# Moving the output stage's loads from SyncE's queue to ScalarE's, in pieces, and spreading the weight loads of a hybrid encoder block

## The chip, the cores and the metric

One Trainium2 chip, all 8 of its cores. Each core computes one of the 8 sequences of the batch, with its own copy of the weights, and the cores exchange nothing. The metric is the device time in microseconds of the slowest core; a profile shows one execution, on whichever core was slowest in it.

## What is computed

One layer and a final norm, for x of (8, 4096, 1024) in float32:

```
h = rmsnorm(x, norm_g)
q, k, v, z_a, lr_f, lr_b, b_gate, c_gate, h_c, z_c = split(h @ w_in)      # 1024 -> 7200 columns
# (A) 4 heads, dk 128, dv 256: chunked gated linear attention, forward and backward
o   = gla(q, k, v, decay(lr_f)) + flip(gla(flip(q), flip(k), flip(v), decay(lr_b), strict))
y_a = rmsnorm_per_head(o) * gla_norm_g * silu(z_a)
# (B) gated centred convolution of width 3, 1024 channels
y_c = b_gate * conv3(c_gate * h_c) * silu(z_c)
out = rmsnorm(x + concat(y_a, y_c) @ w_out, final_g)
```

## The kernel before

Everything is written out by hand: each engine has its own program, and semaphores tie them together. A "tile" is 128 tokens (32 of them), a "group" 512 tokens (8 of them). Work goes by beats.

- **Beats 0 to 31.** Tiles of x come in on SyncE's queue (SP), are normed and transposed into `hT` (SBUF, bf16, 8 chunks of 128 features). TensorE (PE) runs two of the convolution's four projections (`PARTS`, L334) per beat.
- **Per head h = 0 to 3, first half, 32 beats:** q, k, v and z projections (L399, L416, L433), scan in one direction.
- **Per head, second half, 32 beats:** scores, scan in the other direction, the head's output. For h < 3 PE also runs two conv parts per beat. The head's output goes through `ytok` to the DRAM scratch `yT_scratch`, which the conv's output `yc` also fills: 16 chunks of 128 channels by 4096 tokens.
- **Second half of h = 3, the output stage.** Beat i computes tile i of the last head and, in the same beat, tile i of the output projection. `out_main(t)` (L516 on) multiplies chunks 8 to 15 and 0 to 5 by `wo` (2 x 14 matmuls, L528). `out_finish(t)` (L538), one beat later, adds chunks 6 and 7, which are the last head's own output of that tile: SP turns `ytok` into `yt_c(.., 6, 8)` with one DMA transpose per tile (`y4_tr`, L1353). DVE adds x (`resid`, L968), ACT takes the sum of squares (`rms_out`, L736 to L740), DVE scales (`final`, L980), POOL stores the tile (`out_store`, L1205).

The 14 chunks of a group come back from `yT_scratch` by `yt_load(gq)`, two DMAs (L1362: 8 chunks, 1024 KB; L1363: 6 chunks, 768 KB) into one of two buffers inside `hT`. It is issued by SP at beat 0 (group 1) and at beats 5, 9, ... 25 (groups 2 to 7); it waits only for `out_main` to be done with the group two before. Group 0 is loaded from ACT's queue at beat 25 of the first half (L781, L782). `x4_load(t)` (L1370, 512 KB of x) is issued by SP too, two tiles ahead, behind `y4_tr` of the beat. `t2_load` (L1330, 128 KB) and `k2_tr` (L1318, a transpose per four beats) are also on SP.

PE waits at `out_main` of a group's first tile for the group's loads:

```
if t % 4 == 0:
    e.wait_ge(s_y4[(t // 4) % 2], 32 * (t // 8 + 1))
```

and at `out_finish(t)` for the tile's transpose (`s_yq`).

Weights are loaded by POOL, which casts them from f32 in the DMA: `load_conv_part` (L1092, 512 KB read), four parts at once at the end of a channel block (`load_conv`, called in `yc_out`); `load_head` (L1097, L1100, L1103: q 512 KB, k 512 KB, v and z 2048 KB) at beat 4 for head 0 and at beat 1 of the second half for the next one; the eight conv rows of `wo` (`wo_t(8..15)`) four at beat 3 and four at beat 7 of head 3's first half.

Of the kernel before, what the change touches and what calls it, by code (L numbers as in the profile page):

```python
# [131 lines left out]
def build():  # L132
# [17 lines left out]
    with ExitStack() as st:  # L150
# [84 lines left out]

        x4 = [sb("x4_%d" % i, [128, D], F32) for i in range(3)]
        r4 = [sb("r4_%d" % i, [128, D], F32) for i in range(3)]
        fg = sb("fg", [128, D], F32)
# [59 lines left out]
        s_fg = sem("fg_loaded")  # L298
        s_y4 = [sem("yt_loaded%d" % i) for i in range(2)]
# [9 lines left out]
        with nc.Block() as block:  # L309
            @block.tensor  # L310
            def _(e):
# [107 lines left out]
                def vz(h, i):  # L419
                    n = n1(h, i)  # L420
                    bank = 5 - i % 2
                    if i == 0:
                        e.wait_ge(s_whvz, 16 * (h + 1))
# [196 lines left out]
            def _(e):  # L620
# [120 lines left out]

                out_junk = conv_rest[:, 0:512].bitcast(BF16)
# [20 lines left out]
                for h in range(NH):  # L763
                    for i in range(NT):
# [11 lines left out]
                        if h == 3 and i == 25:  # L776
                            for k in range(2):
                                e.wait_ge(s_yst[k], 16 * 24)
                                e.wait_ge(s_ycst[k], 16 * NU // 2)
                            e.wait_ge(s_vz, 3 * NT + 24)  # L780
                            e.dma_start(out=yt_c(0, 8, 16), in_=yT_v[:, 8:16, 0:512]).then_inc(s_y4[0], 16)  # L781
                            e.dma_start(out=yt_c(0, 0, 6), in_=yT_v[:, 0:6, 0:512]).then_inc(s_y4[0], 16)  # L782
# [301 lines left out]
            def _(e):  # L1084
# [4 lines left out]
                def load_conv_part(c, p):  # L1089
                    if c >= 2:  # L1090
                        e.wait_ge(s_pc[p], (15, 16)[c % 2] if c < 4 else 16 + 8 * (c - 3))
                    e.dma_start(out=wc[c % 2][p][:], in_=wcv_d[c, p]).then_inc(s_wc[c % 2][p], 16)  # L1092

                def load_head(h):
                    if h:
                        e.wait_ge(s_q, NG * h)
                    e.dma_start(out=whq[:], in_=whq_d[h]).then_inc(s_whq, 16)  # L1097
                    if h:
                        e.wait_ge(s_k, NG * h)
                    e.dma_start(out=whk[:], in_=whk_d[h]).then_inc(s_whk, 16)  # L1100
                    if h:
                        e.wait_ge(s_vz, NT * h)
                    e.dma_start(out=whvz[:], in_=whvz_d[h]).then_inc(s_whvz, 16)  # L1103
# [36 lines left out]
                def yc_out(u, p):  # L1140
# [13 lines left out]
                    if g == NG - 1 and c + 2 < KC and u >= 14:  # L1154
                        load_conv(c + 2)
# [50 lines left out]

                e.memset(stat4[:], 0.0).then_inc(s_pad, 1)
# [38 lines left out]
                for h in range(NH):  # L1246
                    for i in range(NT):
# [12 lines left out]
                        if h == 3 and jj == 3 and G < 2:  # L1260

                            e.wait_ge(s_vz, 3 * NT + 4 * (G + 1))
                            for c in range(12 - 4 * G, 16 - 4 * G):
                                e.dma_start(out=wo_t(c), in_=wo_d[c]).then_inc(s_wo[c - 8], 16)
                        if h == 3 and 12 <= i < 24 and (i - 12) % 3 < 2:
                            wo_scale((i - 12) // 3 * 2 + (i - 12) % 3)
                    for i in range(NT):
# [3 lines left out]
                        if i == 1 and h < 3:  # L1271
                            load_head(h + 1)
# [15 lines left out]
            def _(e):  # L1288
# [67 lines left out]
                def yt_load(gq):  # L1356
                    if gq == 1:
                        e.wait_ge(s_vz, 4 * NT)
                    else:
                        e.wait_ge(s_main, 4 * (gq - 1))  # L1360
                    tok = slice(gq * 512, (gq + 1) * 512)
                    e.dma_start(out=yt_c(gq, 8, 16), in_=yT_v[:, 8:16, tok]).then_inc(s_y4[gq % 2], 16)  # L1362
# [114 lines left out]
```

## Time and profile before

| | us |
|---|---|
| median of 3 runs | 1186.15 |
| lowest and highest | 1181.73, 1187.71 |
| the profiled execution, its own time | 1187.18 |
| its span (core 1, the slowest) | 1185.6 |
| spans of the 8 cores | 1170.7 to 1185.6 |
| PE busy | 1136.1 (96%) |
| DVE, ACT, POOL busy | 738.0, 696.0, 460.0 |

The span is from the first to the last instruction of the core; the execution's own time is 1.6 us longer. A busy time counts an engine as busy while any of its instructions runs. A landing is the time from a DMA's issue to its last semaphore increment. Times inside the rows below count from the span's start.

### The profile page before, as it was taken

The numbers are of one execution on the slowest core, as the hardware profiler recorded it, in microseconds if no ns is written. First come the engines' busy times: TensorE is split into PE (matmuls) and PEld (weight loads), VectorE is DVE, ScalarE is ACT, GpSimd is POOL, SyncE is SP. The second block draws the span as 40 slices with busy tenths as digits, with TensorE's granted clock in tenths as the row PEclk, the third lists the DMA queues.
The fourth block names the chain that finished last, engine by engine and source line by source line (L and its number), as shares of the span: only waits on it lengthen the run. The fifth ranks groups of instructions, "written<-read, shape, count | busy, mean of one in ns | idle before, by whom it ended". The sixth has DMA issues, their size and how long they took to land.

```text
span 1185.6 us, 25356 instructions; the slowest of 8 cores (1170.7 to 1185.6 us)
## 1 busy us (share of the span) xinstructions
PE 1136.1 (96%) x5940; PEld 550.4 (46%) x5940; DVE 738.0 (62%) x1298; ACT 696.0 (59%) x1805; POOL 460.0 (39%) x760
## 2 busy tenths in 40 slices
PE   5999999999999999999999999999999999999897
PEld 3445444445554444555544445554444444444443
DVE  4676666656677766677776657667766444443444
ACT  5667667755566777555667765656677433333232
POOL 4555553443443444444434343343566211111111
PEclk9999999999999999999999999999999999999999
DMA  9864052153462312536314243433365877777783
GB/s 225 196 180 147 23 85 72 54 116 90 93 124 61 82 59 76 105 93 121 86 47 93 59 107 85 95 90 68 79 164 169 238 207 222 223 209 178 224 230 114
DMA packets 148479, 147.90 MB, mean 125 GB/s; under 512 B 71600, under 2 KB 120880, under 8 KB 147824
## 3 DMA queue, kind: packets, MB, share of 16 engines
q1 hardware_dynamic: 134192, 110.82, 34.0%
q0 software_dynamic: 12320, 33.63, 13.8%
q10 hardware_dynamic: 1824, 1.84, 0.5%
q8 instruction: 55, 0.90, 0.3%
q14 instruction: 88, 0.72, 0.2%
HBM read 101.87 MB, written 46.14 MB: 125 GB/s over the span
## 4 chain that ended last, share of the span: by engine, by line
PE 64%; ACT 11%; issue 10%; DMA 8%; DVE 6%; DVEq 1%; ACTq 0%; POOL 0%; SPq 0%; POOLq 0%
PE pb L334 34%; PE pb L528 12%; PE pb L433 5%; DMA hT<-ytok 5%; PE pb L538 2%; DMA wc<-wcv 2%; ACT cumb L684 1%; DVE qb L881 1%; ACT v L693 1%; PE pb L399 1%; DVE kf L890 1%; PE pb L505 1%; ACT spb L667 1%; PE pb L507 1%; PE pb L510 1%
## 5 line engine op out<-in xcount | busy, mean ns | idle before, releaser
L334 PE MATMUL pb<-hT,wc 128*128 128x512 bf16 x2040 | 472.8, 379 | 5.3 <-DMA wc<-wcv 2.9
L334 PEld LDWEIGHTS pb<-hT,wc 128*128 128x128 bf16 x2040 | 196.9, 98 | 214.4 <-issue 11.3
L433 PE MATMUL pb<-whvz_sb,hT 128*128 128x512 bf16 x1024 | 239.0, 379 | 0.0
L528 PE MATMUL pb<-hT 128*128 128x512 bf16 x896 | 207.2, 383 | 0.1
L1187 POOL TENSOR_SCALAR s2c<-s,Dall 128x256 bf16<-128x256 f32 x124 | 64.2, 518 | 233.0 <-DVE s L919 231.5
L1149 POOL TENSOR_TENSOR yc<-t,bz 128x512 bf16<-128x512 f32 (+2 forms) x64 | 81.3, 1271 | 176.1 <-DVE t L851 176.1
L433 PEld LDWEIGHTS pb<-whvz_sb,hT 128*128 128x128 bf16 x1024 | 98.9, 98 | 107.0 <-issue 0.6
L528 PEld LDWEIGHTS pb<-hT 128*128 128x128 bf16 x896 | 88.4, 99 | 101.5 <-issue 4.9
L919 DVE SCALAR_TENSOR_TENSOR s<-s,Dall,pb 128x256 f32<-128x256 f32 x240 | 113.8, 474 | 30.8 <-POOL sst L1176 19.4
L710 ACT ACTIVATE attm<-pb 128x128 bf16<-128x128 f32 x128 | 35.4, 277 | 145.7 <-PE pb L483 138.6
L1193 POOL TENSOR_TENSOR zc<-zc,sgz 128x512 f32<-128x512 f32 x64 | 89.9, 1404 | 63.7 <-ACT sgz L703 63.5
L736 ACT ACTIVATE conv_rest<-r 128x1024 bf16<-128x1024 f32 x31 | 32.8, 1057 | 127.3 <-DVE r L968 127.3
L1176 POOL TENSOR_SCALAR sst<-s,Dall 128x256 bf16<-128x256 f32 x124 | 61.9, 500 | 115.9 <-DVE s L919 96.4
L935 DVE CAST_PREDICATED attm<-maskp,pb 128x128 bf16<-128x128 uint16 x128 | 37.1, 290 | 105.6 <-ACT attm L710 103.0
L909 DVE COPY zc<-pb 128x256 f32<-128x256 f32 x128 | 53.8, 420 | 61.7 <-ACT sgz L697 59.1
L957 DVE SCALAR_TENSOR_TENSOR ytok<-pb,stat,t2i 128x256 bf16<-128x256 f32 x112 | 53.9, 482 | 60.3 <-ACT stat L631 60.3
L693 ACT ACTIVATE v<-pb 128x256 bf16<-128x256 f32 x128 | 48.3, 377 | 72.5 <-PE pb L433 72.3
L827 DVE TENSOR_TENSOR bz<-pb,sg 128x512 f32<-128x512 f32 x64 | 44.3, 692 | 57.7 <-ACT sg L646 57.7
L859 DVE TENSOR_TENSOR_SCAN cumf<-rm,spf 128x512 f32<-128x512 f32 x32 | 39.3, 1229 | 36.9 <-ACT spf L665 36.8
L399 PE MATMUL pb<-hT,whq_sb 128*128 128x512 bf16 x256 | 60.5, 379 | 0.7 <-DVE u L834 0.7
L416 PE MATMUL pb<-hT,whk_sb 128*128 128x512 bf16 x256 | 60.5, 379 | 0.4 <-DVE bz L838 0.4
L968 DVE TENSOR_TENSOR r<-pb,x 128x512 f32<-128x512 f32 x64 | 41.2, 686 | 26.1 <-PE pb L538 26.1
(120 smaller groups left out, 1736.2 us busy)
## 6 DMA issues: line engine op xcount, KB each, us to landing
xt<-x SPq DMA_DIRECT2D x32, 512.0 KB, 5.9
x<-x SPq DMA_DIRECT2D x32, 512.0 KB, 5.1
out<-r POOLq DMA_DIRECT2D x31, 512.0 KB, 5.3
t_scratch<-zc SPq DMA_DIRECT2D x56, 256.0 KB, 2.2
t2i<-t_scratch SPq DMA_DIRECT2D x112, 128.0 KB, 2.6
wc<-wcv POOLq DMA_DIRECT2D x32, 256.0 KB, 7.3
hT<-yT_scratch SPq DMA_DIRECT2D x7, 1024.0 KB, 7.3
yT_scratch<-yc SPq DMA_DIRECT2D x48, 128.0 KB, 2.8
```

Of the source, the lines that this page charges most:

```text
L334: ins = e.matmul(pb[p][:, :], lhsT=wc[c % 2][p][:, k, :], rhs=h_grp(g, k), start=(k == 0), stop=(k == KC - 1))
L399: ins = e.matmul(pb[bank][:, :], lhsT=whq[:, k, :], rhs=h_grp(g, k), start=(k == 0), stop=(k == KC - 1))
L416: ins = e.matmul(pb[bank][:, :], lhsT=whk[:, k, :], rhs=h_grp(g, k), start=(k == 0), stop=(k == KC - 1))
L433: ins = e.matmul(pb[bank][:, :], lhsT=h_blk(n, k), rhs=whvz[:, k, :], start=(k == 0), stop=(k == KC - 1))
L528: ins = e.matmul(pb[bank][:, :], lhsT=yt_c(t // 4, c, c + 1)[:, 0, (t % 4) * 128:(t % 4 + 1) * 128], rhs=wo_t(c)[:, half * 512:(half + 1) ...
L693: e.activation(out=v[:, n, :], in_=pb[bank][:, 0:256], func=AF.Copy).then_inc(s_v, 1)
L919: e.scalar_tensor_tensor(out=s32[s % 3][:], in0=s32[(s - 1) % 3][:], scalar=decay, in1=pb[7][:, 0:256], op0=ALU.mult, op1=ALU.add).then_in ...
L957: e.scalar_tensor_tensor(out=o, in0=pb[obank(h, i)][:, 0:256].rearrange("p (j t) -> p j t", j=2), scalar=stat_cols(NT + a)[2], in1=t2.rear ...
L1149: e.tensor_tensor(out=yc[u % 2][:, lo:hi], in0=tt1[:, lo:hi], in1=bzt[u % 2][:, lo:hi], op=ALU.mult).then_inc(s_yc, 1)
L1176: e.tensor_scalar(out=sst[:, m, :], in0=s32[s % 3][:], scalar1=Dall[:, h % 2, n:n + 1], scalar2=1.0, op0=ALU.mult, op1=ALU.mult).then_inc( ...
L1187: e.tensor_scalar(out=s2c[i % 2][:], in0=s32[s % 3][:], scalar1=Dall[:, 1 - h % 2, n:n + 1], scalar2=1.0, op0=ALU.mult, op1=ALU.mult).then ...
L1193: e.tensor_tensor(out=zc[P % 3][:], in0=zc[P % 3][:], in1=sgz[P % 2][:], op=ALU.mult).then_inc(s_t2z, 1)
```

## The change

Four things move. The arithmetic, its tiles and its order on PE and DVE stay.

1. **Output stage.** `yt_load` of groups 1 to 7 and `x4_load` of tiles 3 to 31 go from SP to ACT, behind `rms_out(i - 1)` of beat i. A group comes in four DMAs (4, 4, 3 and 3 chunks: 512, 512, 384 and 384 KB): the first two in the beat in which both DMAs were issued before (0, 5, 9, ... 25), the other two a beat later. PE waits for all four (64 instead of 32).
2. **Group 0** goes from ACT's queue to POOL's, one piece per beat at beats 25 to 28 of head 3's first half. `x4_load(0..2)` go from beats 29 to 31 to beats 22 to 24 of that half, and `fg` (the final norm's gains) from the output stage to beat 3 of that half; `fg` is allocated ahead of `x4` and `r4` for that.
3. **Head weights.** q, k and four quarters of v/z are loaded at beats 6, 8, ... 16 (head 0) and at beats 4, 7, ... 19 of the second half (the next heads).
4. **Conv weights** of blocks 3 to 7 one part per unit of two beats, block 2 as before; the eight `wo` rows one per beat at beats 4 to 11.

```diff
@@ PE, out_main
                     if t % 4 == 0:
-                        e.wait_ge(s_y4[(t // 4) % 2], 32 * (t // 8 + 1))
+                        if t == 0:
+                            e.wait_ge(s_y40, 64)
+                        else:
+                            e.wait_ge(s_y4[(t // 4) % 2], 64 * (t // 8 + (t // 4) % 2))
@@ ACT
+                def yt_load(gq, part):
+                    if gq == 1:
...
+                    else:
+                        e.wait_ge(s_main, 4 * (gq - 1))
+                    c0, c1 = ((8, 12), (12, 16), (0, 3), (3, 6))[part]
+                    e.dma_start(out=yt_c(gq, c0, c1), in_=yT_v[:, c0:c1, gq * 512:(gq + 1) * 512]).then_inc(s_y4[gq % 2], 16)
+
+                def x4_load(t):
+                    e.wait_ge(s_r, 2 * (t - 2))
+                    e.dma_start(out=x4[t % 3][:], in_=x_d[t * 128:(t + 1) * 128, :]).then_inc(s_x4[t % 3], 16)
...
-                        if h == 3 and i == 25:
...
-                            e.dma_start(out=yt_c(0, 8, 16), in_=yT_v[:, 8:16, 0:512]).then_inc(s_y4[0], 16)
-                            e.dma_start(out=yt_c(0, 0, 6), in_=yT_v[:, 0:6, 0:512]).then_inc(s_y4[0], 16)
...
                             rms_o(h, i)
                             if i:
                                 rms_out(i - 1)
+                            if 1 <= i < NT - 2:
+                                x4_load(i + 2)
+                            if i < 2:
+                                yt_load(1, 2 * i)
+                                yt_load(1, 2 * i + 1)
+                            elif i % 4 in (1, 2) and 5 <= i < 28:
+                                yt_load(i // 4 + 1, 2 * (i % 4) - 2)
+                                yt_load(i // 4 + 1, 2 * (i % 4) - 1)
@@ POOL
-                def load_head(h):
+                def load_head(h, part):
...
+                        ks = slice(2 * part - 4, 2 * part - 2)
+                        e.dma_start(out=whvz[:, ks, :], in_=whvz_d[h][:, ks, :]).then_inc(s_whvz, 16)
...
-                    if g == NG - 1 and c + 2 < KC and u >= 14:
-                        load_conv(c + 2)
+                    if u == 14:
+                        load_conv(2)
+                    for part in range(4):
+
+                        if u >= 15 and (u - part) % 8 == 7 and u - part < NU - 16:
+                            load_conv_part((u - part + 9) // 8, part)
...
-                        load_head(0)
+                    if 6 <= b <= 16 and b % 2 == 0:
+                        load_head(0, b // 2 - 3)
...
+                        if h == 3 and 25 <= i < 29:
+                            yt_load(0, i - 25)
...
-                        if i == 1 and h < 3:
-                            load_head(h + 1)
+                        if h < 3 and i % 3 == 1 and 4 <= i < 22:
+                            load_head(h + 1, i // 3 - 1)
@@ SP
-                        if h == 3 and i >= 29:
-                            x4_load(i - 29)
+                        if h == 3 and i == 3:
+                            e.wait_ge(s_pc[B], NU)
+                            e.dma_start(out=fg[:], in_=fg_d.partition_broadcast(128)).then_inc(s_fg, 16)
+                        if h == 3 and 22 <= i < 25:
+                            x4_load(i - 22)
...
-                        if h == 3 and i == 0:
-                            yt_load(1)
-                            e.dma_start(out=fg[:], in_=fg_d.partition_broadcast(128)).then_inc(s_fg, 16)
-                        if h == 3 and i % 4 == 1 and 1 < i < 28:
-                            yt_load(i // 4 + 1)
-                        if h == 3 and 1 <= i < NT - 2:
-                            x4_load(i + 2)
```

SP before, in the output stage, from beat 8 to beat 10: `hT<-ytok` is the tile's transpose, `hT<-yT_scratch` the group's load, `x_2<-x` a tile of x, `t2i` and `k_1` small ones.

```order
L1353 DMA_TRANSPOSE hT<-ytok 128x2x128
L1370 DMA x_1<-x 128x1024
L1330 DMA t2i<-t_scratch 128x256
L1353 DMA_TRANSPOSE hT<-ytok 128x2x128
L1362 DMA hT<-yT_scratch 128x8x512
L1363 DMA hT<-yT_scratch 128x6x512
L1370 DMA x_2<-x 128x1024
L1330 DMA t2i<-t_scratch 128x256
```

SP now, in the same place:

```order
L1395 DMA_TRANSPOSE hT<-ytok 128x2x128
L1372 DMA t2i<-t_scratch 128x256
L1395 DMA_TRANSPOSE hT<-ytok 128x2x128
L1360 DMA_TRANSPOSE k_0<-kf 128x4x128
L1372 DMA t2i<-t_scratch 128x256
```

Only transposes and the small `t2i` loads are left on SP. ACT before, one beat of the output stage (beat 6, with `rms_o` at L627 to L631):

```order
L710 ACTIVATE attm<-pb 128x128
L627 ACTIVATE pb,stat<-pb 128x256
L629 ACTIVATE stat<-stat 128x1
L631 ACTIVATE stat<-stat 128x1
L736 ACTIVATE conv_rest,stat<-r_2 128x1024
L738 ACTIVATE stat<-stat 128x1
L740 ACTIVATE stat<-stat 128x1
```

ACT now, the end of beat 5 and beat 6 (the same lines have moved down by five):

```order
L760 DMA x_1<-x 128x1024
L756 DMA hT<-yT_scratch 128x4x512 x2
L715 ACTIVATE attm<-pb 128x128
L632 ACTIVATE pb,stat<-pb 128x256
L634 ACTIVATE stat<-stat 128x1
L636 ACTIVATE stat<-stat 128x1
L741 ACTIVATE conv_rest,stat<-r_2 128x1024
L743 ACTIVATE stat<-stat 128x1
L745 ACTIVATE stat<-stat 128x1
L760 DMA x_2<-x 128x1024
L756 DMA hT<-yT_scratch 128x3x512 x2
L715 ACTIVATE attm<-pb 128x128
```

A beat's loads now stand behind `rms_out`, and ahead of the next `attm`. POOL now, at beats 25 to 28 of head 3's first half; `sst` is the state's cast, `zc` the product for z:

```order
L1223 TENSOR_TENSOR zc<-zc,sgz 128x512
L1244 DMA hT<-yT_scratch 128x4x512
L1206 TENSOR_SCALAR sst<-s_1,Dall 128x256
L1244 DMA hT<-yT_scratch 128x4x512
L1206 TENSOR_SCALAR sst<-s_2,Dall 128x256
L1223 TENSOR_TENSOR zc<-zc,sgz 128x512
L1244 DMA hT<-yT_scratch 128x3x512
L1206 TENSOR_SCALAR sst<-s_0,Dall 128x256
L1244 DMA hT<-yT_scratch 128x3x512
```

Group 0's last piece stands behind the cast of beat 28, where the two whole loads stood at beat 25 on ACT.

## Rows read from the trace of the kernel before

**Rows 1.** Spans of three cores, with the mean granted clock.

```profile
core 1: 1185.6 us, clock 0.995
core 3: 1170.7 us, clock 0.998
core 4: 1183.0 us, clock 0.997
```

**Rows 2.** Stretches of core 1: length, busy PE, PEld, DVE, ACT, POOL; clock, DMA share, GB/s.

```profile
160.00:925.00 765.00, 751.63 (x3837) 363.14 (x3836) 518.33 (x975) 508.79 (x1297) 344.33 (x574) 1.00 0.39 92
...
966.00:983.00 17.00, 16.35 (x84) 7.79 (x82) 7.37 (x12) 6.52 (x22) 2.07 (x4) 1.00 0.96 284
...
1074.50:1080.50 6.00, 5.91 (x23) 2.53 (x24) 1.29 (x2) 1.55 (x4) 0.00 (x0) 0.72 1.03 288
```

**Rows 3.** Whom PE of core 1 waited for: us in total, times, longest.

```profile
PE pb L320 <- DVE xn L813: 11.6, 3, 7.7
PE pb L538 <- DMA hT<-ytok: 10.8, 6, 3.0
```

**Rows 4.** Chain that ended last, output stage of core 1: start, us, what.

```profile
923.55 3.25 PE pb L528 x14
...
970.11 8.97 DMA hT<-ytok
...
1063.62 10.83 DMA hT<-ytok
...
1075.62 4.71 PE pb L528 x14
```

**Rows 5.** The same chain on core 3: out_main(0) and out_main(31), first halves.

```profile
923.74 3.25 PE pb L528 x14
...
1154.33 3.02 PE pb L528 x14
```

**Rows 6.** The same chain on core 4: its first out_main.

```profile
925.85 3.25 PE pb L528 x14
```

**Rows 7.** SP of core 1 around beats 5 and 6: start, us, line, DMA.

```profile
963.90 0.52 SPq L1362 DMA_DIRECT2D hT<-yT_scratch  x1
964.47 0.57 SPq L1363 DMA_DIRECT2D hT<-yT_scratch  x1
965.57 0.34 SPq L1370 DMA_DIRECT2D x<-x  x1
```

**Rows 8.** DMAs of core 1 from 920 to 1186: count, KB each, median landing.

```profile
out<-r POOLq DMA_DIRECT2D x31, 512.0 KB, 5.3
hT<-yT_scratch SPq DMA_DIRECT2D x7, 1024.0 KB, 7.3
hT<-yT_scratch SPq DMA_DIRECT2D x7, 768.0 KB, 12.3
hT<-ytok SPq DMA_TRANSPOSE x32, 2.4
```

**Rows 9.** The same of core 3, from 940 to 1165.

```profile
hT<-yT_scratch SPq DMA_DIRECT2D x6, 768.0 KB, 9.9
```

**Rows 10.** Landing on core 1: POOL's out store issued at 964.3, SP's x load issued at 965.6.

```profile
DMA to landing us min/median/max: 7.3/7.3/7.3
DMA to landing us min/median/max: 11.3/11.3/11.3
```

**Rows 11.** ACT of core 1: group 0's issue, then the end of rms_out(0) and the next attm.

```profile
912.42 0.60 ACTq L782 DMA_DIRECT2D hT<-yT_scratch  x1
...
937.30 0.20 ACT L740 ACTIVATE stat<-stat 128x1 f32<-128x1 f32 x1
937.99 0.28 ACT L710 ACTIVATE attm<-pb 128x128 bf16<-128x128 f32 x1 [0.49 <-PE pb L483]
```

**Rows 12.** POOL of core 1: the cast ahead of group 0's last piece; an issue.

```profile
918.65 0.48 POOL L1176 TENSOR_SCALAR sst<-s,Dall 128x256 bf16<-128x256 f32 x1
...
971.79 0.57 POOL L1205 DMA_DIRECT2D out<-r  x1 [2.17 <-DVE r L980]
```

More of the change, by code:

```diff
@@ L298, in build @@
         s_fg = sem("fg_loaded")
+        s_y40 = sem("first_yt_loaded")
         s_y4 = [sem("yt_loaded%d" % i) for i in range(2)]
@@ L422, in vz @@
                     if i == 0:
-                        e.wait_ge(s_whvz, 16 * (h + 1))
+                        e.wait_ge(s_whvz, 64 * (h + 1))
                         if h:
@@ L740, in rms_out @@
                     e.activation(out=rstd, in_=lnv, func=AF.Exp, scale=-0.5).then_inc(s_rstd4, 1)
+                def yt_load(gq, part):
+                    if gq == 1:
+                        e.wait_ge(s_vz, NT * NH)
+                        for k in range(2):
+                            e.wait_ge(s_yst[k], 16 * 24)
+                            e.wait_ge(s_ycst[k], 16 * NU // 2)
+                    else:
[5 more added lines that the diff above has]
+                    e.dma_start(out=x4[t % 3][:], in_=x_d[t * 128:(t + 1) * 128, :]).then_inc(s_x4[t % 3], 16)
                 out_junk = conv_rest[:, 0:512].bitcast(BF16)
@@ L775, in _ @@
                             z_pair(16 * h + i // 2)
-                        if h == 3 and i == 25:
[L777 to L780, printed above, removed]
-                            e.dma_start(out=yt_c(0, 8, 16), in_=yT_v[:, 8:16, 0:512]).then_inc(s_y4[0], 16)
-                            e.dma_start(out=yt_c(0, 0, 6), in_=yT_v[:, 0:6, 0:512]).then_inc(s_y4[0], 16)
                         for u, p in PARTS[b1(h, i)]:
@@ L1092, in load_conv_part @@
                     e.dma_start(out=wc[c % 2][p][:], in_=wcv_d[c, p]).then_inc(s_wc[c % 2][p], 16)
-                def load_head(h):
[L1095 to L1103, printed above, removed]
+                def load_head(h, part):
+                    if part == 0:
+                        if h:
+                            e.wait_ge(s_q, NG * h)
+                        e.dma_start(out=whq[:], in_=whq_d[h]).then_inc(s_whq, 16)
+                    elif part == 1:
+                        if h:
+                            e.wait_ge(s_k, NG * h)
+                        e.dma_start(out=whk[:], in_=whk_d[h]).then_inc(s_whk, 16)
+                    else:
+                        if h:
+                            e.wait_ge(s_vz, NT * h)
+                        ks = slice(2 * part - 4, 2 * part - 2)
+                        e.dma_start(out=whvz[:, ks, :], in_=whvz_d[h][:, ks, :]).then_inc(s_whvz, 16)
                 def x_scale(t):
@@ L1205, in out_store, with yt_load @@
                     e.dma_start(out=out_d[t * 128:(t + 1) * 128, :], in_=r4[t % 3][:]).then_inc(s_out[t % 3], 16)
+                def yt_load(gq, part):
+                    if part == 0:
+                        for k in range(2):
+                            e.wait_ge(s_yst[k], 16 * 24)
+                            e.wait_ge(s_ycst[k], 16 * NU // 2)
+                        e.wait_ge(s_vz, 3 * NT + 24)
+                    c0, c1 = ((8, 12), (12, 16), (0, 3), (3, 6))[part]
+                    e.dma_start(out=yt_c(gq, c0, c1), in_=yT_v[:, c0:c1, gq * 512:(gq + 1) * 512]).then_inc(s_y40, 16)
                 e.memset(stat4[:], 0.0).then_inc(s_pad, 1)
@@ L1259, in _ @@
                             yc_out(u, p)
[L1260 to L1264, printed above, removed]
+                        if h == 3 and 4 <= i < 12:
+                            c = i + 8 if i < 8 else i
+                            e.wait_ge(s_vz, 3 * NT + 4 * (i // 4))
+                            e.dma_start(out=wo_t(c), in_=wo_d[c]).then_inc(s_wo[c - 8], 16)
+                        if h == 3 and 25 <= i < 29:
+                            yt_load(0, i - 25)
                         if h == 3 and 12 <= i < 24 and (i - 12) % 3 < 2:
@@ L1354, in y4_tr @@
                                           in_=ytok[(t // 2) % 2][:].rearrange("p j n t -> p (j n t)")[:, (t % 2) * 256:(t % 2) * 256 + 256]).then_inc(s_yq[t % 2], 16)
[L1356 to L1362, printed above, removed]
-                    e.dma_start(out=yt_c(gq, 0, 6), in_=yT_v[:, 0:6, tok]).then_inc(s_y4[gq % 2], 16)
                 def x4_load(t):
-                    if t == 0:
-                        e.wait_ge(s_pc[B], NU)
-                    if t >= 3:
-                        e.wait_ge(s_r, 2 * (t - 2))
                     e.dma_start(out=x4[t % 3][:], in_=x_d[t * 128:(t + 1) * 128, :]).then_inc(s_x4[t % 3], 16)
```

2 lines of the change are left out of this document (1 added, 1 removed).

## The prediction
> **What bounds the kernel now.** I read the spans of the cores first, then the stretches, the waits of PE, the chain that ended last on three cores, and last the landings of the DMAs. The spans show that the eight cores, which do the same work, lie up to 15 us apart [rows 1]: something that isn't work sets the time of the longer ones. In the stretch from 160 to 925 PE of core 1 is busy 751.6 of 765 us with the clock at its full level, and the DMA engines are busy 39% [rows 2]: nothing that only moves weight loads can give much there. PE's waits hold two entries above 10 us: the first tiles of x at the start, 11.6, and the output stage's transposes, 10.8 in six waits [rows 3]. The chain on core 1 shows the second: out_main, out_main, and once per group a transpose that takes 8.97 to 10.83 us to land [rows 4], where most take 2.4 [rows 8]. SP's timeline says why: the group's 1024 and 768 KB are issued at 963.90 and 964.47, a tile of x behind them, and the transpose of the next beat at 970.11 joins the same queue [rows 4, 7]. Core 3 has the same instructions and no such step in its chain: from out_main(0) to out_main(31) 1154.33 - 923.74 = 230.6 us, **7.44 us a tile**, and 1170.7 - 923.74 = 247.0 to the end [rows 1, 5]. Core 1 needs 1185.6 - 923.55 = 262.0 [rows 1, 4]. So the disturbance costs core 1 15.1 us: 10.8 of waits, and stretches like the one behind the wait at 1074, where 14 matmuls take 4.71 us instead of 3.02 and the granted clock is 0.72 in the mean, so partly at its lower level of 1.2 GHz [rows 2, 4].
>
> The profiled execution took 1187.18, 1.6 more than its span, and 1.0 more than the median of the runs.
>
> **The floor.** If no core waited in the output stage, the slowest would be the one that enters it last. Core 4 enters at 925.85 [rows 6]; 925.85 + 247.0 = 1172.8, with 1.6 around the span **1174.4**. That is all that the change can win: 12.8 us, 1.1%.
>
> **Transposes.** SP keeps the transposes and the 128 KB loads only. A landing of about 8 us is free: in the six waits of 1.8 us in the mean the landings on the chain are 9.0 to 10.8. What a transpose costs beside a full ACT queue no row shows. Its ends: 2.4, when nothing is in the way, and 11.3, the landing of the x load issued behind the group on SP [rows 8, 10]. The nearest row is POOL's store of 512 KB, issued at 964.3 on a queue of its own, in the same traffic: 7.3, against its median of 5.3 [rows 8, 10]. A transpose has fewer bytes, so I take 4 to 6, inside the 8: the 15 us of core 1 go. The Trainium skill (DMA: Bandwidth & Descriptors, "Issuing engines are not separate DMA queues") says that DMAs of different engines interleave on the same 16 DMA engines and that issuing them from several saves only the sequencer's issue time. By that rule the transpose still lands behind the group's bytes and nothing is won; the row on POOL's store speaks half against it, since that store passed bytes issued before the x load.
>
> **ACT's own time.** rms_out(0) ends at 937.5 and the next attm starts at 937.99; issues on ACT took 0.60 for 768 KB, on SP 0.34 for x [rows 7, 11]. So x and two pieces take 0.34 + 2 x 0.6 = 1.5, the next attm comes 1.0 late, and with it that tile's transpose, in 14 of 32 beats. With 2 to 3 us left of the 8, that costs nothing; if transposes landed in 7 or more it would cost up to 1.0 each. In the other beats x alone ends before attm's inputs are there.
>
> **What becomes late next: the group's own loads.** Before, 1792 KB went out at 963.9 for out_main(8) at 923.55 + 8 x 7.44 = 983.1, 19.2 us ahead, and landed in 0.6 + 12.3 = 12.9 [rows 7, 8]. Now the last two pieces go out a beat later, and behind rms_out, 6.5 us into the beat (937.5 against out_main(1) at 923.55 + 7.44 = 931.0). From ACT's first issue in beat 5 to out_main(8) there are 3 x 7.44 - 6.5 = 15.8 us, and ACT's queue must have moved two x tiles and the group, 2816 KB. Three readings. By landings on core 1: (12.9 - 2.4) / 1792 x 2816 + 2.4 = 18.9, so 3.1 late. By those on core 3 (9.9 + 0.6 = 10.5): 15.1, in time [rows 8, 9]. By bytes: 2.88 MB, about 0.7 of stores and 0.45 of small transfers make 4.0 MB; at the 284 GB/s of the stretch 966 to 983, whose DMA engines were busy 96% [rows 2], that is 14.1 + 2.4 = 16.5, 0.7 late. Below nothing it can't go: PE doesn't wait there now. I take the middle of 0 and 3.1, **1.6 us in each of groups 2 to 7, 9.6 us**. Group 1's pieces are out by beat 1 for use in beat 4: nothing.
>
> **Group 0.** Its last piece stands behind POOL's cast at 918.65, which ends at 919.13; the issue takes 0.57 [rows 12]. A store of 512 KB on that queue lands in 5.3 from its issue [rows 8]; 384 KB behind 384 KB I take as the same. 919.2 + 5.3 = 924.5, or 925 with a full issue ahead of it, against out_main(0) at 923.55: **1.3 us**, between 0 and 3.
>
> **The rest costs nothing.** PE is full from 160 to 925 and waits on no weights there that the waits' top shows; three more issues per head of 0.57 on POOL, which is busy 344 of 765 us, are covered by that idle time, and if they weren't, each would delay one cast by 0.6. The start waits for x, whose loads come before any that is moved.
>
> **Sum.** 1174.4 + 1.3 + 9.6 = 1185.3 against the profiled 1187.2; 1.0 lower for the median: **1184**. A measurement of this kernel can tell about 0.5% from no change, 5.9 us, so faster means under 1180.2 and slower over 1192.1.
>
> **Rivals.**
> *Clean gain.* The loads land in time, as core 3's landings say, because the x tiles, with 4 KB rows, go faster than the group's, and ACT's queue gets more than its share beside POOL's. For it: core 3, and the 0.7 of the count by bytes. Against it: seven of eight cores are more disturbed than core 3 now. It gives 1174.4 + 1.3 - 1.0 = 1175 (1174 with group 0 in time). 31%.
> *The new wait is the larger one.* Place: PE at out_main(8), (12), ... (28), waiting for a group's last piece. At core 1's landings it is 3.1 each, 18.6 in all; three of the six would also be long enough to bring the 1.7 us that the chain loses in out_main behind the wait at 1074. 1174.4 + 1.3 + 18.6 + 5 - 1.0 = 1198. It decides from 2.9 us a group on (1192.1 + 1.0 - 1174.4 - 1.3 = 17.4 over six). For it: the slowest core sets the time, and core 1's landings are the longest I read; two heavy beats stand back to back. Against it: a queue that is late by 3 us has the two light beats behind them to catch up. 18%.
> *The queues don't help.* By the skill's rule above, as a mechanism here: the transposes go on landing in 9 to 11 us, core 1 keeps its 15.1, group 0 adds 1.3. 1187.2 + 1.3 - 1.0 = 1187.5. For it: the same bytes in the same engines. Against it: 7.3 against 11.3 [rows 10]. 7%.
>
> **How the numbers follow.** The forecast has 44%; with 0.7 to 2.5 us a group its own range is 1179 to 1190, of which I give 4 points to faster, 38 to the same and 2 to slower. Faster: 31 + 4 = 35%. The same: 38 + 7 = 45%. Slower: 18 + 2 = 20%. The range for 8 in 10 goes from the clean gain, 1174, to just short of the larger new wait, 1197.
>
> **What would show it.** PE's waits: the entry of out_finish on `hT<-ytok` under 2 us, the transposes' longest landing under 8. In its place an entry of out_main on `hT<-yT_scratch`: six or seven waits, 8 to 12 us, one of them about 1 us at 924. The landings of ACT's 384 KB pieces: medians 7 to 9. attm one us late in two beats of four. Spans of the eight cores closer together than now. I am wrong if out_main doesn't wait (clean gain), if its waits pass 17 us (slower), if the transposes still take 9 us (no help from the queue), or if PE's busy share between 160 and 925 moves by more than 2 us.

## The result, and the profile after

| | before | after |
|---|---|---|
| median of 21 runs each, us | 1187.71 | 1189.89 |
| ratio to before, 95% interval | | 1.0032 [1.0016, 1.0048] |
| profiled execution, us | 1187.18 | 1186.73 |
| spans of the eight cores in it, us | 1170.7 to 1185.6 | 1179.0 to 1185.2 |
| PE's waits in the output stage for transposes, slowest core | 10.8 in six | 2.0 in one |
| PE's waits there for a group's pieces | none | 7.8 in five |

The changed kernel is 0.3% slower: less than the 0.5% that the prediction set as its bound of no change, but its interval lies wholly above 1. The medians count every run, of which 8 before and 7 after were longer by 2.6% and more, the change's with a lower granted clock on one die; without these the medians are 1185.66 and 1189.13, and all ratios and mean cores below leave such runs out. The profiled execution of after lies 2.4 below the latter median, that of before 1.5 above its own, so the two profiles side by side look better for the change than the runs do.

The cores of the changed kernel, each with its mean granted clock:

```profile
core 0: 1184.0 us, clock 0.995
core 1: 1180.5 us, clock 0.997
core 2: 1184.8 us, clock 0.996
core 3: 1181.1 us, clock 0.996
core 4: 1184.4 us, clock 0.995
core 5: 1179.0 us, clock 0.998
core 6: 1181.0 us, clock 0.996
core 7: 1185.2 us, clock 0.995
```

Before, core 3 took 1170.7 and core 1 1185.6 [rows 1]. Now no core is under 1179: the spread is gone, but at the slow end. The entries of PE's waits on core 7, the slowest (us in total, times, longest), that answer to rows 3:

```profile
PE pb L321 <- DVE xn L834: 11.9, 3, 7.8
PE pb L533 <- DMA hT<-yT_scratch: 7.8, 5, 3.4
...
PE pb L543 <- DMA hT<-ytok: 2.0, 1, 2.0
```

L533 is out_main, L543 out_finish. The transposes' entry fell from 10.8 in six waits to one of 2.0, and out_main, which waited for nothing on core 1, waits five times. The chain that ended last on core 7 (start, us, what) shows three of these waits, and how the first comes about:

```profile
919.36 0.64 POOL hT L1244
920.00 0.20 issue
920.20 0.43 POOL sst L1206
920.63 6.68 DMA hT<-yT_scratch
927.31 0.35 issue
927.65 4.93 PE pb L533 x14
...
935.38 6.12 DMA hT<-ytok
941.50 0.14 issue
941.63 1.38 PE pb L543 x4
943.01 4.35 PE pb L533 x14
...
985.63 8.22 DMA hT<-yT_scratch
993.86 0.24 issue
994.10 3.18 PE pb L533 x14
```

Group 0's last piece goes out at 920.63 and lands 6.68 us later, so out_main(0) starts at 927.65; PE was free at 924.3. Tile 0's transpose lands in 6.12, 2.0 too late. Group 2's last piece, issued in beat 6 at 985.63, lands in 8.22. Behind each of the first two waits stand slow matmuls: 14 of out_main(0) take 4.93, where cores without a wait show 3.25 [rows 4, 5, 6], and 14 of out_main(1) take 4.35, where 3.02 is usual; the four of out_finish(0) take 1.38 instead of 0.86. On PE's timeline that is 1.7 us each time, beside core 3 before. The stretches of core 7 (length, busy PE, PEld, DVE, ACT, POOL; clock, DMA share, GB/s) show why:

```profile
160.00:925.00 765.00, 751.29 (x3833) 362.11 (x3831) 518.46 (x974) 508.54 (x1297) 355.69 (x587) 1.00 0.48 94
925.00:932.00 7.00, 4.34 (x13) 1.69 (x14) 0.72 (x2) 1.13 (x3) 1.74 (x2) 0.76 0.54 127
932.00:945.00 13.00, 10.99 (x52) 5.03 (x51) 3.69 (x8) 3.41 (x12) 0.95 (x2) 0.89 0.34 91
```

The granted clock was 0.76 and 0.89 there, so partly at its 1.2 GHz level, each time behind a wait of PE (3.4 and 2.0 us). Not every core pays this: out_main(0) waits 2.8 to 3.4 us on all eight, but the clock from 925 to 932 is 0.76 to 0.88 on five and 1.00 on cores 1, 5 and 6. From 160 to 925 nothing moved: 751.3 us busy, before 751.6 [rows 2]. The DMAs of core 7 from 920 to 1186 (count, KB each, median us to landing), answering to rows 8:

```profile
out<-r POOLq DMA_DIRECT2D x31, 512.0 KB, 4.3
x<-x ACTq DMA_DIRECT2D x29, 512.0 KB, 4.6
hT<-yT_scratch ACTq DMA_DIRECT2D x14, 512.0 KB, 6.8
hT<-yT_scratch ACTq DMA_DIRECT2D x14, 384.0 KB, 7.0
...
hT<-yT_scratch POOLq DMA_DIRECT2D x2, 384.0 KB, 6.3
hT<-ytok SPq DMA_TRANSPOSE x32, 3.4
```

The transposes' median is 3.4, where core 1 before had 2.4, but their longest landing, 11.3 on core 1 before (10.83 on its chain), is 6.6 on core 7 and 7.0 on core 1 now. The x loads landed in 4.6.

Why tile 0's transpose is late is an order that the change turned round. Before, SP issued that transpose ahead of group 1's load in the same beat, here on core 1:

```profile
929.32 1.15 SPq L1353 DMA_TRANSPOSE hT<-ytok  x1
930.56 0.52 SPq L1362 DMA_DIRECT2D hT<-yT_scratch  x1
```

Now ACT issues group 1's first two pieces 0.8 us before SP issues the transpose at 935.38, on core 7:

```profile
934.61 1.09 ACTq L756 DMA_DIRECT2D hT<-yT_scratch  x2
```

In the kernel before, tile 0's transpose cost no core anything; it was tile 1's, behind group 1's load, that five cores waited for (0.9 to 2.8 us). Out_main(0) waited there too, for the whole loads on ACT, but only on cores 0 and 2, for 0.3 and 1.1 us.

**The account of core 7.** Free for out_main(0) at 924.3; + 3.4 (group 0) + 247.0 (an undisturbed output stage, from rows 1 and 5) + 2.0 (tile 0's transpose) + 4.4 (four waits in groups 2 to 7) + 1.7 + 1.7 (the slow matmuls behind the first two waits) = 1184.5, against a span of 1185.2. 0.7 stays unassigned; on the chain four halves of out_main behind the later waits took 3.18 instead of 3.02, which would be most of it.

### The profile page after: what moved, and what is told of

It is laid out like the page before. It is cut to its first block, busy times and chain, and to the rows that moved or that the text cites. A ratio compares the mean times of both kernels' runs of the same rounds, so it can differ in the third digit from the quotient of the medians.

```text
span 1185.2 us, 25436 instructions; the slowest of 8 cores (1179.0 to 1185.2 us)
## 1 busy us (share of the span) xinstructions
PE 1136.3 (96%) x5940; PEld 549.6 (46%) x5940; DVE 736.9 (62%) x1298; ACT 694.4 (59%) x1805; POOL 473.5 (40%) x776
## 4 chain that ended last, share of the span: by engine, by line
PE 66%; ACT 10%; issue 9%; DVE 6%; DMA 6%; ACTq 1%; DVEq 1%; POOL 0%; SPq 0%; POOLq 0%
PE pb L335 34%; PE pb L533 13%; PE pb L434 6%; DMA hT<-yT_scratch 3%; PE pb L543 2%; DMA wc<-wcv 2%; PE pb L400 1%; ACT cumb L689 1%; DVE qb L902 1%; PE pb L417 1%; ACT v L698 1%; PE pb L506 1%; DVE kf L911 1%; ACT spb L672 1%; PE pb L508 1%
## 5 line engine op out<-in xcount | busy, mean ns | idle before, releaser
L533 PE MATMUL pb<-hT 128*128 128x512 bf16 x896 | 206.9, 383 | 7.8 <-DMA hT<-yT_scratch 7.8
L533 PEld LDWEIGHTS pb<-hT 128*128 128x128 bf16 x896 | 88.1, 99 | 110.3 <-issue 14.0
L838 DVE TENSOR_TENSOR hT<-pb,gexp 128x1024 bf16<-128x1024 bf16 x32 | 39.0, 1221 | 26.9 <-PE pb L321 26.9
```

Source lines behind the costliest of these rows:

```text
L533: ins = e.matmul(pb[bank][:, :], lhsT=yt_c(t // 4, c, c + 1)[:, 0, (t % 4) * 128:(t % 4 + 1) * 128], rhs=wo_t(c)[:, half * 512:(half + 1) ...
```

## The experiments

Three places of loss had to be told apart: group 0 on POOL, tile 0's transpose, and the pieces of groups 2 to 7; beside them stood the spread weights. Twelve kernels ran. A "mean core" below is the mean of the eight cores' spans over a kernel's runs; it tells more than the slowest core where the waits move from core to core. The kernel before ran again in each batch, and its mean core differs by 0.9 us between them; for the change's own batch it isn't known.

| kernel | ratio to before, interval | mean core, us (before in the same batch) |
|---|---|---|
| the change (own 21 runs) | 1.0032 [1.0016, 1.0048] | 1183.6 |
| g0_act | 1.0015 [0.9994, 1.0036] | 1180.1 (1177.3) |
| early | 0.9982 [0.9959, 1.0005] | 1179.1 (1177.3) |
| weights | 1.0028 [1.0003, 1.0053] | 1179.4 (1177.3) |
| queue | 1.0012 [0.9985, 1.0040] | 1179.5 (1177.3) |
| oldw | 1.0045 [1.0027, 1.0063] | 1183.4 (1176.6) |
| g1_late | 1.0050 [1.0032, 1.0069] | 1181.8 (1176.6) |
| pieces | 1.0010 [0.9991, 1.0028] | 1178.8 (1176.6) |
| best | 0.9941 [0.9924, 0.9959] | 1172.0 (1176.6) |
| g0_act_x4 | 0.9991 [0.9970, 1.0011] | 1179.9 (1177.5) |
| g0_pool | 0.9995 [0.9977, 1.0013] | 1179.6 (1177.5) |
| x4_back | 1.0067 [1.0044, 1.0090] | 1187.5 (1177.5) |
| best_w | 0.9910 [0.9877, 0.9942] | 1172.5 (1177.5) |

### Groups 2 to 7 a beat earlier (early)

```diff
-                            elif i % 4 in (1, 2) and 5 <= i < 28:
-                                yt_load(i // 4 + 1, 2 * (i % 4) - 2)
-                                yt_load(i // 4 + 1, 2 * (i % 4) - 1)
+                            elif i % 4 < 2 and 4 <= i < 28:
+                                yt_load(i // 4 + 1, 2 * (i % 4))
+                                yt_load(i // 4 + 1, 2 * (i % 4) + 1)
```

> The changed kernel with the four pieces of groups 2 to 7 issued one beat earlier each (beats 4 and 5, 8 and 9, ... instead of 5 and 6, 9 and 10, ...), group 0 and 1 as in the changed kernel. Theory A: out_main of tiles 8 to 28 no longer waits for its group; those waits were 0.9 to 4.6 us on a core, so the ratio to the kernel before is 1.003 - 0.003 = 1.000. Rival B (the pieces are late because the queue is full, not because they go out late): waits stay within 1 us of what they were, ratio 1.003.

Measured 0.9982 [0.9959, 1.0005]: no longer slower than before, and 0.5% below the change, with intervals that don't meet. The waits of groups 2 to 7 are gone from every core; of core 4 only the first two of the stage are left:

```profile
PE pb L533 <- DMA hT<-yT_scratch: 3.6, 1, 3.6
PE pb L543 <- DMA hT<-ytok: 2.5, 1, 2.5
```

Theory A holds: the pieces of groups 2 to 7 are late because they are issued late. Their landings are about what they were, 5.9 and 7.0 in the median on core 4, and 6.8 and 7.0 on the change's core 7. One beat, 7.4 us, covers it. Out_main(0) still waits, 2.2 to 4.2 us.

### Group 0 on ACT again, in four pieces (g0_act, g0_act_x4)

```diff
@@ ACT
+                        if h == 3 and i == 25:
+                            for part in range(4):
+                                yt_load(0, part)
@@ POOL
-                        if h == 3 and 25 <= i < 29:
-                            yt_load(0, i - 25)
```

> The changed kernel with one part undone: group 0 goes back to ACT's queue at beat 25, in its four pieces. Theory A (what the change loses, it loses at the door of the output stage: out_main(0) waits 2.8 to 3.4 us for group 0's last piece, 1.6 us of the clock's lower level behind it): out_main(0) waits under 0.5 us, the stage begins 3 us earlier, and the ratio to the kernel before is 1.003 - 0.004 = 0.999. Rival B (group 0's wait is hidden anyway by what follows, the loss lies in the groups' own waits): out_main(0) no longer waits, but the waits of groups 2 to 7 grow by as much, ratio 1.002 to 1.004.

Measured 1.0015 [0.9994, 1.0036], between what the two theories forecast, with an interval that overlaps the change's. out_main(0) waits no more (under 0.5 us on all cores), but part of the gain goes to a wait that I hadn't expected. On core 0, ACT's timeline (start, us, line, operation) has the four issues as one piece, and the v of the next beat behind it:

```profile
914.31 4.18 ACTq L756 DMA_DIRECT2D hT<-yT_scratch  x4
918.58 0.38 ACT L698 ACTIVATE v<-pb 128x256 bf16<-128x256 f32 x1 [3.94 <-issue]
```

PE then waits for the state's chain, which hangs on that v:

```profile
PE pb L449 <- DVE s L943: 3.3, 2, 3.1
```

and in the stretch from 915 to 925 PE is busy 6.67 of 10 us, at a clock of 0.83. Cores 0, 2, 4 and 7 wait 2.9 to 3.5 us for s there, the other four 1.4. The share of the DMA engines in the 10 us before was 0.89: SP's three x tiles, early in the change, were on their way. Cores 1, 3 and 5, with shares of 0.71 to 0.75, issued the four in 2.5 us. So g0_act_x4 puts those back as well:

```diff
-                        if h == 3 and 22 <= i < 25:
-                            x4_load(i - 22)
+                        if h == 3 and i >= 29:
+                            x4_load(i - 29)
```

> As g0_act (group 0's four pieces issued by ACT at beat 25), with the first three tiles of x back at beats 29 to 31, so that they aren't in the queues when ACT issues. In g0_act those four issues took 0.41 to 1.35 us, 4.2 us from the first to the last with what lies between, and PE waited 4.2 us in all for sgz. Theory A (an issue grows long when other loads fill the DMA engines): the four issues take under 0.6 us each, PE's wait for sgz falls under 2 us, out_main(0) comes near 924 on most cores, and the time is 1 to 3 us below g0_act's, ratio to before 0.997 to 1.001. Rival B (the price is that of four issues on ACT, whatever the traffic): 1.0 us or more for at least two of the four, the wait for sgz stays at 3 to 5 us, ratio as g0_act's 1.0015 within 0.001.

The same two rows of core 0, and its stretches before and behind the issues:

```profile
913.44 2.50 ACTq L756 DMA_DIRECT2D hT<-yT_scratch  x4
916.05 0.38 ACT L698 ACTIVATE v<-pb 128x256 bf16<-128x256 f32 x1 [2.27 <-issue]
...
905.00:915.00 10.00, 9.95 (x48) 4.68 (x49) 6.45 (x11) 8.20 (x18) 5.43 (x9) 1.00 0.22 61
915.00:925.00 10.00, 8.43 (x43) 3.84 (x43) 4.45 (x12) 5.63 (x14) 3.98 (x7) 1.00 0.94 274
```

Four issues take 2.50 us instead of 4.18, with DMA shares of 0.22 and 0.89 ahead of them; by the chain the last two are 0.37 and 0.43, where g0_act's were 0.41 and 1.35. The wait for s is 1.7 instead of 3.3 and at most 1.7 on any core, and the clock stays at its full level. Now all eight cores issue the four in 2.5 us. Theory A holds for the issues, though four in a row still cost PE 1.4 us on every core. In the time the gain isn't shown: 0.9991 is 0.0024 below g0_act's with overlapping intervals, and the mean cores are 1179.9 and 1180.1. out_main(0) starts at 924.9 to 926.3, not at 924.

### Group 0 on POOL, earlier (g0_pool) and with x behind it (x4_back)

```diff
@@ g0_pool, POOL
-                        if h == 3 and 25 <= i < 29:
-                            yt_load(0, i - 25)
+                        if h == 3 and 25 <= i < 27:
+                            yt_load(0, 2 * i - 50)
+                            yt_load(0, 2 * i - 49)
```

> The changed kernel, with POOL issuing group 0's pieces two at beat 25 and two at beat 26 in place of one per beat up to 28: the last goes out some 3.5 us earlier. Theory A (group 0 is late because its last piece goes out late): out_main(0)'s wait, 2.8 to 3.4 us on every core, falls under 0.5, the slow stretch behind it goes too, and the time falls by 3 to 5 us below the changed kernel's, ratio to before 0.999 to 1.001 (tile 0's transpose and groups 2 to 7 still wait). Rival B (the pieces land late because of the traffic of those beats, x among it, whenever they go out): the wait stays above 2 us and the ratio at 1.003. Rival C (POOL's issues of 0.8 us, two in a row, make its casts late): a wait of PE for sst or zc of 1 us or more at 912 to 920 takes its place, ratio 1.001 to 1.003.

POOL of core 1 issued the last of the four at 917.6; in the change the same core issued it at 920.35:

```profile
914.77 1.60 POOL L1244 DMA_DIRECT2D hT<-yT_scratch  x2
916.40 0.49 POOL L1206 TENSOR_SCALAR sst<-s,Dall 128x256 bf16<-128x256 f32 x1
916.83 1.55 POOL L1244 DMA_DIRECT2D hT<-yT_scratch  x2
```

out_main(0)'s wait fell to 1.0, 0.6, 1.0, 1.1, 1.5, 0.8, under 0.5 and 2.2 on cores 0 to 7, from 2.8 to 3.4, and behind the waits of up to 1.5 us the matmuls are fast again (3.25 for 14 on core 1). The ratio went from 1.0032 to 0.9995, with no wait for sst or zc, so rival C is out: A in its direction, with a third of the wait left. The rest fits B: the last piece went out earlier (2.7 us on core 1), but on the seven cores whose chain shows it it landed in 6.9 to 8.5 us, where the change's took 6.0 to 6.7.

x4_back is the change with only SP's edit shown above for g0_act_x4.

> The changed kernel, with only the first three tiles of x back at beats 29 to 31. Tells whether their early loading is part of group 0's lateness. Theory A (the last piece's issue sets it): out_main(0)'s wait stays at 2.5 to 3.5 us, or grows, since x then stands in the same traffic; ratio 1.003 to 1.005. Rival B (the early x tiles fill the DMA engines at beats 22 to 25 and hold group 0 back): the wait falls under 1.5 us and the ratio under 1.001.

The worst of all, 1.0067 [1.0044, 1.0090]. out_main(0) waits 4.5 to 8.6 us; on core 5 the chain has the last piece with (start, us, what)

```profile
920.58 11.90 DMA hT<-yT_scratch
932.48 0.35 issue
932.83 5.42 PE pb L533 x14
```

So the early x tiles are what keeps group 0's wait on POOL at 3 us and not at 6: with 1.5 MB of x in the same beats the last piece lands in 7.8 to 11.9 us on the eight cores, where the change's lands in 6.0 to 6.7. B is refuted in its sign. The later groups' waits reach 7.7 us here too, so not all of the 1.0067 is group 0's.

### Group 1 later (g1_late)

```diff
-                            if i < 2:
-                                yt_load(1, 2 * i)
-                                yt_load(1, 2 * i + 1)
+                            if 1 <= i < 3:
+                                yt_load(1, 2 * i - 2)
+                                yt_load(1, 2 * i - 1)
```

> The changed kernel with group 1's pieces issued in beats 1 and 2 instead of 0 and 1. In the changed kernel out_finish(0) waits 1.6 to 2.6 us for tile 0's transpose, which SP issues just after ACT has issued group 1's first two pieces. Theory A (transposes are slowed by a full ACT queue to 5.7 to 6.1 us and only this one has too little room): that wait goes, out_main(4) doesn't wait instead, the spans fall by 2 us. Rival B (the transpose is late because its beat was stretched by group 0's wait): it stays over 1 us.

Tile 0's transpose no longer makes PE wait on any core, so it was group 1's first two pieces, issued by ACT just ahead of it, that held it. Rival B is out, for out_main(0) still waits 2.9 to 4.4 us. But now out_main(4) waits on three cores (1.2 to 2.0 us) and out_main(8) on seven (0.6 to 2.6), where in the change only out_main(8) waited, on six cores (0.6 to 1.6). The slowest core gained nothing (1.0050; the mean core 1.8 us less). That group 1's later pieces push group 2's is likely, and not shown. No run has this shift alone with a gain; best has it with earlier pieces behind it.

### The queue alone, then the pieces, on the kernel before (queue, pieces)

queue moves both loads, with whole groups, to ACT at the same beats; group 0, the first x tiles and all weights are as before.

```diff
+                            if 1 <= i < NT - 2:
+                                x4_load(i + 2)
+                            if i == 0:
+                                yt_load(1)
+                            if i % 4 == 1 and 1 < i < 28:
+                                yt_load(i // 4 + 1)
```

> The kernel before with only the queue changed: yt_load of groups 1 to 7 (two DMAs, same beats) and x4_load of tiles 3 to 31 on ACT behind rms_out, group 0 and the weights as before. Theory A (the gain of the transposes is real and whole): transposes land in under 8 us, out_finish waits under 2 us, out_main doesn't wait, ratio 0.991 to 0.994 (slowest core near 1174 to 1177). Rival B (the same bytes on the same engines, so another queue doesn't help): out_finish still waits 5 us or more on the slowest core, ratio 0.998 to 1.002.

1.0012 [0.9985, 1.0040]: no change, as rival B forecast. Its reason doesn't hold, though: the waits on later transposes shrank to 0 to 3.5 us a core, but tile 0's costs 2.8 to 4.9 on every core; on core 4 that leaves

```profile
PE pb L538 <- DMA hT<-ytok: 6.8, 4, 4.9
```

and on core 1 the first transpose lands in 7.92:

```profile
933.83 7.92 DMA hT<-ytok
941.76 0.14 issue
941.89 1.02 PE pb L538 x4
```

A queue of its own therefore does not shield a transpose from 1792 KB issued at once on another; it shortens the landing. pieces then splits those loads as the change does, over two beats:

> Run queue with the groups in four pieces over two beats, as in the changed kernel; group 0, x of tiles 0 to 2 and the weights as in the kernel before. Theory A: out_main(8) to (28) wait 1 to 4.5 us in all, as in the changed kernel, out_main(0) waits under 1; the slowest core is 1 to 3 us over run queue's, ratio 1.001 to 1.003. Rival B (the pieces are harmless and the changed kernel's loss all comes from group 0): no such waits, ratio that of queue or less, 1.000.

1.0010 [0.9991, 1.0028]. Tile 0's wait is 1.3 to 4.0, that of groups 2 to 7 0.8 to 4.9 a core, as theory A had it: the waits of the change, without group 0's 3 us. The difference of the mean cores to the change, 1183.6 - 1178.8 = 4.8 us across two batches, is about what group 0's move costs with its slow matmuls (3.4 + 1.7 on core 7).

### The weights (weights, oldw)

weights is the kernel before with the spread weights alone, oldw the change without them.

> The kernel before with only the weight loads spread (conv parts one per unit, a head's weights in six loads, wo rows one per beat); the output stage as before. Theory A: nothing, ratio 0.999 to 1.001, PE busy from 160 to 925 within 1 us of 751.6. Rival B (the spread costs POOL time that the scans wait for): PE's waits for the state grow by over 2 us and the ratio is 1.002 or more; then the change loses here and not in the output stage.

> The changed kernel with the weight loads put back as they were (four conv parts at once, a head's weights in three loads at one beat, wo rows four at a time); the output stage as changed. Run weights was 0.3% over the kernel before, with an interval that nearly holds 1. Theory A (the weights' spread costs nothing, that was chance): ratio 1.002 to 1.004 as for the changed kernel, mean of the eight cores' spans within 0.7 us of its 1183.6 less 0 to 1. Rival B (the spread costs 2 us): the mean of the spans falls by 2 us or more and the ratio to 1.001.

1.0028 [1.0003, 1.0053] and 1.0045 [1.0027, 1.0063]. The first lies above its theory A's 1.001, the second just above 1.004, with its mean core where A had it. The two contradict each other if the weights had a price of their own: adding them seemed to cost 0.3%, taking them out gained nothing (mean core 1183.4 against 1183.6). In the trace of weights, PE is busy as long as before from 160 to 925 (751.2 to 751.9 us on six cores; on cores 0 and 6 matmul records are missing), and the only wait there that might be theirs is ktok <- kb, 1.0 to 1.3 us on cores 6 and 0.

### A version that beats both (best, best_w)

best is pieces with both shifts, group 1 at beats 1 and 2 and groups 2 to 7 a beat earlier:

```diff
+                            if 1 <= i < 3:
+                                yt_load(1, 2 * i - 2)
+                                yt_load(1, 2 * i - 1)
+                            elif i % 4 < 2 and 4 <= i < 28:
+                                yt_load(i // 4 + 1, 2 * (i % 4))
+                                yt_load(i // 4 + 1, 2 * (i % 4) + 1)
```

> Run pieces with each piece a beat earlier for groups 2 to 7 and group 1 in beats 1 and 2: group 0 and weights as before, transposes alone on SP with the 128 KB loads, nothing issued ahead of tile 0's transpose. Theory A (the three waits found are all there is): no wait for a transpose or a group over 1 us, all cores like the undisturbed core 3 of before, spans 1171 to 1176, ratio 0.990 to 0.993. Rival B (the DMA engines are full and a wait will turn up elsewhere): waits of 4 us or more in the output stage, ratio over 0.996.

0.9941 [0.9924, 0.9959], spans of 1170.4 to 1173.3 in the profiled execution. Theory A holds: no core waits more than 0.4 us for a DMA in the output stage; all that is left to PE of core 4 from 915 on:

```profile
PE pb L528 <- DMA hT<-yT_scratch: 0.4, 1, 0.4
PE pb L448 <- DVE s L939: 0.2, 1, 0.2
```

It is the prediction's floor: 1172.8 there, as the span of the slowest core. best_w adds the spread weights.

> The fastest version so far (the kernel before with the later groups in pieces on ACT, a beat earlier; 0.994 of before), with the spread weights of the change added. The weights alone came out at 1.0028, but taking them out of the change gained nothing. Theory A (the spread weights cost nothing of their own; the 1.0028 was disturbance in the output stage): ratio 0.992 to 0.996, spans of the cores 1170 to 1174 as without them, no wait above 1 us in the stretch 160 to 925. Rival B (they cost about 2 us a core by delaying POOL or by traffic): all spans 2 us longer, ratio 0.996 to 0.998.

0.9910 [0.9877, 0.9942], from three runs; the mean core is 1172.5 beside 1172.0. The lower ratio comes from the kernel before, which was slower in that batch; the two versions are alike. Rival B, 2 us a core, is out: the mean cores lie 0.5 apart. best_w and the change differ in the loads for the output stage alone: where and when group 0, the first tiles of x and `fg` go out, and in which beats the pieces do.

## Why the prediction went as it did

- **The time.** 1184 was forecast, 1189.9 measured. It lies in the range, and in the case of no change, which had the largest chance; but it is 5.9 us above the forecast, and on the other side of the kernel before. Only 1.4 of that stands between the sum for a profiled execution, 1185.3, and the one profiled, 1186.7. The larger part is the last term, "1.0 lower for the median", taken from three runs of the kernel before: the change's median lies 3.2 above its profiled execution. The changed kernel's other executions were worse than the one traced (mean core 1183.6 against 1182.5); which waits grew in them, no trace shows.
- **The step that failed: group 0, "1.3 us, between 0 and 3".** It waited 2.8 to 3.4 us on every core, at the upper end or above it. Two inputs were off. The issue was priced by POOL's store of 512 KB, 0.57, and took 0.79 to 0.84; the landing by that store's 5.3, and took 6.7, 1.4 of the 2.1 us that core 7 waited beyond the forecast. A store was the wrong row for it: stores landed in 4.3 here, POOL's 384 KB pieces in 6.3. The Trainium skill (DMA: Bandwidth & Descriptors, "Anatomy of one DMA — SWDGE (gpsimd) path") gives 2.0 us plus the bytes over 436 KB per us for one such DMA, some 2.9 for 384 KB by an estimate; the trace's 6.0 to 6.7 for the last piece don't agree, nor do x4_back's 7.8 to 11.9. That run shows that other loads in those beats lengthen the landing; what makes up the 6.0 to 6.7 no run separates. And the step stopped at the wait: on five cores slower matmuls stand behind it, 1.7 us on core 7, which the prediction had only in the rival of the larger new wait.
- **Missing, and the second step that failed: tile 0's transpose.** It was put at nothing, and cost 1.6 to 2.6 us on every core, with 1.7 of slow matmuls behind it on core 7. The prediction gave all transposes 8 us of free landing; tile 0's has about 4 (it landed in 6.12 and cost 2.0), and group 1's pieces go out just ahead of it. "Group 1's pieces are out by beat 1 for use in beat 4: nothing" looked only at who uses them, not at whom they pass: on SP the transpose of the beat had gone out first. g1_late shows it.
- **Oversized: groups 2 to 7, 9.6 us.** Right in mechanism and place, and early proves it; it measured 1.5 to 4.7 a core, 4.4 on core 7. x tiles landed in 4.6, faster than the sum by core 1's landings allowed, which may be why the group behind them came sooner. In the profiled execution the errors in size nearly cancel: 925.85 + 1.3 + 9.6 = 936.8 was predicted for entry and losses of the slowest core, and 924.3 + 3.4 + 4.4 + 2.0 + 3.4 = 937.5 was found. That the sum was close there is luck.
- **The transposes' landings: right, apart from tile 0's room.** Longest landing 6.1 to 7.0 on cores 0, 1, 3 and 7, predicted under 8; the value taken, 4 to 6, is a little low for the longest. The Trainium skill (DMA: Bandwidth & Descriptors, "Issuing engines are not separate DMA queues") says that issuing from several engines saves only the issue time. By that rule 9 to 11 us would have stayed. This trace, and queue's smaller waits on later transposes, disagree with it; its other half, that DMAs of different engines share the same DMA engines, is what queue's 7.92 and x4_back's 11.9 show.
- **ACT's own time: right in the change, wrong as a rule.** With attm about 1 us late in the beats with pieces, PE waited for no transpose but tile 0's, as forecast. ACT of core 7 in beat 5:

```profile
977.11 0.34 ACTq L760 DMA_DIRECT2D x<-x  x1
977.53 0.95 ACTq L756 DMA_DIRECT2D hT<-yT_scratch  x2
978.63 0.28 ACT L715 ACTIVATE attm<-pb 128x128 bf16<-128x128 f32 x1 [1.68 <-PE pb L511]
```

  In g0_act the same engine's issues of 4.18 us stopped PE.
- **Weights: nothing that oldw (0.2 us in the mean core) or best_w (0.5) could find**; that weights alone measured 1.0028 is left open. A chance reading at the interval's edge and an effect on when cores reach the output stage are both possible.
- **The floor: right in size, wrong in reach.** 1172.8 as a span; best has 1173.3. "That is all that the change can win" held, but the change put its own waits on all eight cores. Before, cores differed by 15 us; afterwards each had paid group 0 and tile 0, so in the profiled executions core 3 lost 10 us and core 1 won 5.

What stays open: the 0.7 us of core 7's account; why the change's other runs lie above the traced one; what the early x tiles alone cost, apart from group 0 (g0_act and g0_act_x4 differ by less than their intervals); which of best's two shifts gives how much; and why single cores of the kernel before go undisturbed.

## What to carry to other kernels

Moving loads to another queue moves the wait too: look at the first use of each kind, where the lead is shortest, and at what goes out just before it, not only at the repeated case that the chain shows. When a load is cut in pieces, count back from its user with the longest landing seen, and issue the last piece that early; here one beat more turned 0.3% slower into no difference (early), and the version with group 0 as before, group 1 a beat later and the others a beat earlier was 0.6% to 0.9% faster than before (best, best_w). Moving a load to another engine also undoes the order that one queue kept: here tile 0's transpose went out ahead of group 1's load, and now goes out behind its first pieces. When the slowest core sets the time, look at all cores: the change took the large waits off the slowest ones and put smaller ones on every core, and the time came out 0.3% longer.

## What the runs showed of the hardware

- ACT's issue of a DMA isn't a constant. With the DMA engines' share at 0.22 in the 10 us before, the last two of group 0's pieces took 0.37 and 0.43 us and all four 2.50; with it at 0.89 one took 1.35 and the four 4.18 (core 0 of g0_act_x4 and of g0_act). In g0_act the four took 2.5 on cores 1, 3 and 5 (shares of 0.71 to 0.75) and 3.3 to 4.6 on the others (0.85 to 1.06), with one issue of 1.81 on core 4.
- POOL needed 0.79 to 0.84 us for such an issue, two in a row 1.55 to 1.60, ACT 0.43 in the median from 945 to 1170 (0.37 to 0.74).
- After a wait of 2 to 3.4 us PE often, not always, came back partly at 1.2 GHz: in the change 14 matmuls took 4.93 and 4.35 us on core 7 behind waits of 3.4 and 2.0, instead of 3.25 and 3.02, but 3.25 on cores 1, 5 and 6 behind waits of 2.8 to 3.0. After the waits of up to 1.5 us in g0_pool they took 3.25 on every core for which the chain shows them, and 4.93 on core 7 after 2.2. On core 7 of the change the slower matmuls added 1.7 us to each of the two waits.
